# Seven block products for the dilated q and k, the short convolution's projection and the layer-embedding gates

### What does this kernel compute?

```python
def short_conv_mixer(h, w_in, w_conv, w_out):
    gate_b, gate_c, xin = jnp.split(h @ w_in, 3, axis=-1)
    y = gate_b * causal_depthwise_conv(gate_c * xin, w_conv)
    return y @ w_out

def dilated_attention_mixer(h, positions, w_qkv, w_o):
    g_, hh, dh = 3, 8, 128
    qkv = (h @ w_qkv).reshape(b_, s_, 3, g_ * hh, dh)
    q = partial_rotary(qkv[:, :, 0], positions)
    k = partial_rotary(qkv[:, :, 1], positions)
    v = qkv[:, :, 2]
    ...

for i in range(2):
    hn = rmsnorm(h, norm_mix[i])
    mixed = (short_conv_mixer, dilated_attention_mixer)[i](hn, ...)
    h = h + mixed
    h = h + jnp.square(jax.nn.relu(rmsnorm(h, norm_mlp[i]) @ mlp_w_up[i])) @ mlp_w_down[i]
    ple_gate = jax.nn.sigmoid(rmsnorm(h, norm_ple[i]) @ ple_w_gate[i])
    h = h + ple_gate * (p[i] @ ple_w_proj[i])
return rmsnorm(h, norm_final)
```

### What was edited?

The 12 pairs of tiles of the convolution's projection, the 4 pairs of each gate and the 3 pairs (q and k of a group) of each dilated head become seven block products. VectorE combines them; in the dilated heads GpSimd makes the weight sums, in three places, and VectorE rotates from SBUF instead of PSUM. The convolution works on unscaled tiles and multiplies by the norm's factor (and its square) later. The products with the layer embedding are evicted by ScalarE and stand between the gate's block products. In the first layer the gate columns are computed ahead of the values, with a 32-column stationary and a gather, and the later constants are loaded behind the first weights. In the local attention the values of the last two heads are computed inside the last two heads' work. The waits for the last outputs are dropped at the end of three stages. The diff, cut:

```diff
+STAGES = [("up0", 22), ("down0", (4, 4, 3)), ("up1", 22), ("down1", (4, 4, 3)), ("sc_in", 12), ("mup0", 16),
+          ("mdown0", (4, 4, 4, 4)), ("ple0", 4), ("dil", 24), ("mup1", 16), ("mdown1", (4, 4, 4, 4)), ("ple1", 4)]
+STRASSEN, DOWN, _n, _e = {}, {}, 0, 0
+for _name, _size in STAGES:
+    if isinstance(_size, int):
+        STRASSEN[_name] = (len(STRASSEN), _n, _e, _size // 2)
+        _n, _e = _n + _size, _e + _size
+    else:
+        DOWN[_name] = (len(DOWN), _n, _e, _size)
+        _n, _e = _n + 4 * len(_size), _e + 4
...
+    m["PRODQ"] = [psl[:, 1, 0:256], psl[:, 0, 768:1024], psl[:, 0, 0:256], psl[:, 0, 256:512], psl[:, 0, 512:768],
+                  psd[:, 512:768], psl[:, 1, 512:768]]
...
-            load(m["const"][:, CONST_FIRST:], a["const"][:, CONST_FIRST:], s.const_rest)
...
-            cols_phase("even_qk", ew, 2, first_free=lambda sl: None)
+            cols_phase("even_qk", ew, 2, first_free=lambda sl: None,
+                       then=lambda: load(m["const"][:, CONST_FIRST:], a["const"][:, CONST_FIRST:], s.const_rest))
...
+            sp.wait_ge(s.cleared, 4)
+            load(m["WG"][:, :, 0:16], ew.rearrange("(k p) n -> p k n", p=P)[:, :, EVEN_GATES:EVEN_GATES + 16], s.wg_in)
             for sl in range(2):
                 half_done("even_qk")(sl)
                 fill_values(ew, sl, EVEN_V)
-            load(m["WG"], ew.rearrange("(k p) n -> p k n", p=P)[:, :, EVEN_GATES:EVEN_GATES + 16], s.wg_in)
...
-            def strassen(name, width, of):
+                if over:
+                    pe.wait_ge(s.u_out, 2 * (ev + 4))
+
+            def strassen(name, width, of, over=True, between=None, own=None):
...
+                    if between is not None:
+                        between(4 * i + 2 * sl)
                     four(m6, ws["21-11"], b11_12, lambda j: 8 + 3 * j + 3)
+                    if between is not None:
+                        between(4 * i + 2 * sl + 1)
...
-            values(BUFS["even_v"], m["WV"], FILLS["even_v"])
+                    if t == 0 and behind_first is not None:
+                        behind_first()
+
             pe.wait_ge(s.wg_in, 16)
-            for t in range(NT):
-                last = steps(psd[:, t * 16:(t + 1) * 16],
-                             [(H[:, k, t * P:(t + 1) * P], m["WG"][:, k, :]) for k in range(KD)])
+            for u, v in parts(T):
+                for k in range(KD):
+                    j = k % 4
+                    last = mm(psd[32 * j:32 * j + 32, u:v], m["WG"][:, k, :], H[:, k, u:v], start=(k < 4), stop=(k >= 4))
             last.then_inc(s.g_raw, 1)
 
+            def gates():
+                pe.wait_ge(s.g_act, 1)
+                for t in range(NT):
+                    last = mm(psd[:, t * 16:(t + 1) * 16], m["GR"][:, t * P:(t + 1) * P], m["sel16"], start=True, stop=True)
+                last.then_inc(s.g_raw, 1)
+
+            values(BUFS["even_v"], m["WV"], FILLS["even_v"], behind_first=gates)
...
+            values(BUFS["odd_v"] + 3, m["WV1"], width=2 * P)
...
+            def late_values(h, t0, t1):
+
+                if t0 == 0:
+                    pe.wait_ge(s.v1_in, 64)
+                    pe.wait_ge(s.a_ln, 2 * H_ODD)
+                    pe.wait_ge(s.a_raw, H_ODD + h + 2)
+                c = (h - (H_ODD - 2)) * P
+                for t in range(t0, t1):
+                    last = steps(psd[:, t * P:(t + 1) * P],
+                                 [(H[:, k, t * P:(t + 1) * P], WC[0][:, k, c:c + P]) for k in range(KD)])
+                last.then_inc(s.a_lin, 1)
...
-                down_phase(f"mdown{l}")
-                f, b = FILLS[f"ple{l}"], BUFS[f"ple{l}"]
+                down_phase(f"mdown{l}", over=False)
+                name = f"ple{l}"
                 pe.wait_ge(s.ple_in, 48 * (l + 1))
 
-                for i in range(2):
-                    for sl in range(2):
-                        pe.wait_ge(ring_full[sl], 32 * (f + i + 1))
-                        for n in range(2):
-                            c = b + 4 * i + 2 * sl + n
-                            ch = 4 * i + 2 * sl + n
-                            product(0, c, [(WC[sl][:, k, n * P:(n + 1) * P], H[:, k, :]) for k in range(KD)], LAT,
-                                    norm_of=f"ple{2 + l}" if c == b else None)
-                            product(1, c, [(m["WP"][k][:, ch // 2, ch % 2 * P:ch % 2 * P + P], m["PE2"][:, k, :])
-                                           for k in range(2)], LAT)
-
-            f, b = FILLS["sc_in"], BUFS["sc_in"]
-            for u in range(len(SC_ORDER) // 2):
-                pe.wait_ge(ring_full[u % 2], 32 * (f + u // 2 + 1))
-                for n in range(2):
-                    product(n, b + u, [(WC[u % 2][:, k, n * P:(n + 1) * P], H[:, k, :]) for k in range(KD)], LAT,
-                            norm_of="mix2" if u == n == 0 else None)
+                def projection(c, out):
+                    steps(out, [(m["WP"][k][:, c // 2, c % 2 * P:c % 2 * P + P], m["PE2"][:, k, :]) for k in range(2)])\
+                        .then_inc(s.ple_m, 1)
+
+                def later(q):
+                    if q < KD - 2:
+                        if q == 0:
+                            pe.wait_ge(s.n_rs, NORMS.index(f"ple{2 + l}") + 1)
+                        pe.wait_ge(s.ple_out, KD * l + q + 2)
+                        projection(q + 2, psc[:, 0:LAT])
+
+                projection(0, psc[:, 0:LAT])
+                pe.wait_ge(s.u_free, 3 * STRASSEN[name][2])
+                projection(1, psc[:, LAT:1024])
+                strassen(name, LAT, f"ple{2 + l}", between=later, own=KD * l)
+
+            strassen("sc_in", LAT, "mix2", over=False)
...
+            st, base, ev, _ = STRASSEN["dil"]
+            (b12_22, b21_11, b11_22, b21_22, b11_12), weights, _ = m["STR"]["dil"]
+            m1, m2, m3, m4, m5, m6, m7 = m["PRODQ"]
+            B11, B22 = H[:, 0:KD:2, 0:256], H[:, 1:KD:2, 256:LAT]
+
             def dil_head(h, before):
-                def qk(g, n):
-                    if n == 0:
-                        pe.wait_ge(ring_full[g % 2], 32 * (f + 3 * h + g // 2 + 1))
-                    product(n, b + 5 * h + g, [(WC[g % 2][:, k, n * P:(n + 1) * P], H[:, k, :])
-                                               for k in range(KD)], LAT,
-                            norm_of="mix3" if before is None and g == n == 0 else None)
+                def slot(g):
+
+                    n, e = base + 3 * h + g, ev + 3 * h + g
+                    raw, ws, first = WC[g % 2], weights[g], before is None and g == 0
+
+                    def four(out, lhs, rhs, ready):
+
+                        for j in range(4):
+                            if first and ready is None:
+                                pe.wait_ge(s.h_new, H_COUNT["mix3"] - KD + 2 * j + 2)
+                            elif first:
+                                pe.wait_ge(s.u_bs, 20 * st + ready(j))
+                            last = mm(out, lhs[:, j, :], rhs[:, j, :], start=(j == 0), stop=(j == 3))
+                        last.then_inc(s.u_m, 1)
+
+                    def raw_products():
+
+                        pe.wait_ge(s.u_copy, 2 * e)
+                        if g == 0:
+                            pe.wait_ge(buf_free[0], b + 2 * h)
+                        four(m3, raw[:, 0:KD:2, 0:P], b12_22, lambda j: 2 * j + 1)
+                        four(m4, raw[:, 1:KD:2, P:2 * P], b21_11, lambda j: 2 * j + 2)
+
+                    pe.wait_ge(ring_full[g % 2], 32 * (f + 3 * h + g // 2 + 1))
+                    if first:
+                        for q in range(2):
+                            pe.wait_ge(buf_free[q], b)
+                    else:
+                        raw_products()
+                    pe.wait_ge(s.u_ws, n + 1)
+                    pe.wait_ge(s.u_free, 3 * e - 1)
+                    four(m5, ws["sum"][:, :, 0:P], B22, None)
+                    if before is not None and g:
+                        dil_values(before, 2 * g - 1)
+                    if before is not None and g < 2:
+                        dil_turn(before, 2 * g)
+                    four(m2, ws["sum"][:, :, P:2 * P], B11, None)
+                    if first:
+                        raw_products()
+                    pe.wait_ge(s.u_free, 3 * e)
+                    if g == 0:
+                        pe.wait_ge(buf_free[1], b + 2 * h)
+                    four(m1, ws["11+22"], b11_22, lambda j: 8 + 3 * j + 1)
+                    if before is not None and g < 2:
+                        dil_values(before, 2 * g)
+                    pe.wait_ge(s.u_out, 2 * e)
+                    four(m7, ws["12-22"], b21_22, lambda j: 8 + 3 * j + 2)
+                    four(m6, ws["21-11"], b11_12, lambda j: 8 + 3 * j + 3)
+                    if before is not None and g < 2:
+                        dil_turn(before, 2 * g + 1)
+                    return e
 
                 def v_tiles(u, par, c, tiles_of):
```

(199 more changed lines are left out.)

266 lines of the change are left out of this document (146 added, 120 removed).

### What does the profiler show before the change?

The page is one execution under the profiler, slowest core; times in us unless marked ns, Lnnn a source line. Parts: engine busy times, 40 slices in busy tenths (PEclk is TensorE's granted clock), DMA queues, the critical chain, the costliest instruction groups (busy, mean ns, idle before and its releaser), DMA issues.

```text
span 4358.6 us, 44794 instructions
## 1 busy us (share of the span) xinstructions
PE 4157.6 (95%) x17300; PEld 2837.3 (65%) x17300; DVE 1832.2 (42%) x3089; ACT 773.9 (18%) x1232; POOL 625.1 (14%) x576
## 2 busy tenths in 40 slices
PE   8999988898999999998899999999999999999998
PEld 4556567764555554554788844888656766668884
DVE  1023356624444631442556423654443343346543
ACT  2133344412111001552110000000111111110001
POOL 0027754520000300000002000220000000011200
PEclk9899999999999999999999999999999999999999
DMA  4244400011222123111232222232222222222221
GB/s 166 68 137 137 141 20 1 5 45 48 58 58 58 56 69 64 39 33 36 77 87 85 80 77 78 87 101 87 75 63 58 63 63 58 63 72 87 97 87 58
DMA packets 389673, 309.39 MB, mean 71 GB/s; under 512 B 23984, under 2 KB 358192, under 8 KB 389424
## 3 DMA queue, kind: packets, MB, share of 16 engines
q1 hardware_dynamic: 389552, 307.72, 22.9%
HBM read 305.59 MB, written 2.10 MB: 71 GB/s over the span
## 4 chain that ended last, share of the span: by engine, by line
PE 90%; DVE 5%; ACT 2%; issue 1%; DMA 1%; SPq 1%; POOL 0%; ACTq 0%; DVEq 0%
PE ps_lin L693 26%; PE ps_lin L802 14%; PE ps_lin L740 9%; PE ps_d L802 7%; PE ps_lin L676 5%; PE ps_d L740 4%; PE ps_c L802 3%; PE ps_lin L897 3%; PE ps_d L676 2%; PE ps_c L740 2%; PE ps_d L1185 2%; PE ps_lin L1097 2%; PE ps_c L676 1%; PE ps_lin L1076 1%; PE ps_lin L1204 1%
## 5 line engine op out<-in xcount | busy, mean ns | idle before, releaser
L693 PE MATMUL ps_lin<-hid_in,ring 128*128 128x512 f32 (+1 forms) x2176 | 871.1, 557 | 13.5 <-DMA ring<-in_even_w_in 5.0
L693 PEld LDWEIGHTS ps_lin<-hid_in,ring 128*128 128x128 f32 x2176 | 411.1, 191 | 440.4 <-issue 414.8
L693 PE MATMUL ps_lin<-mixed,ring 128*128 128x512 f32 (+1 forms) x640 | 251.2, 555 | 7.2 <-DVE mixed L2250 5.3
L802 PE MATMUL ps_lin<-hid_in,mixed 128*128 128x384 f32 (+1 forms) x704 | 206.4, 446 | 25.1 <-ACT hid_in L1480 25.1
L2548 POOL TENSOR_TENSOR rstd<-square 128x512 f32<-128x512 f32 (+1 forms) x10 | 14.7, 1474 | 1421.4 <-ACT square L1464 1421.4
L740 PE MATMUL ps_lin<-arena,ring 128*128 128x256 f32 (+1 forms) x864 | 214.1, 401 | 0.0
L693 PEld LDWEIGHTS ps_lin<-mixed,ring 128*128 128x128 f32 x640 | 122.7, 192 | 135.2 <-issue 122.5
L802 PE MATMUL ps_lin<-arena,ring 128*128 128x384 f32 (+1 forms) x704 | 197.0, 433 | 0.0
L802 PE MATMUL ps_d<-arena,mixed 128*128 128x384 f32 (+1 forms) x704 | 196.7, 432 | 0.0
L802 PEld LDWEIGHTS ps_lin<-hid_in,mixed 128*128 128x128 f32 x704 | 136.7, 196 | 87.9 <-issue 20.4
L740 PEld LDWEIGHTS ps_lin<-arena,ring 128*128 128x128 f32 x864 | 164.1, 190 | 41.2 <-issue 0.2
(11 more groups left out here) (429 smaller groups left out, 6729.5 us busy)
## 6 DMA issues: line engine op xcount, KB each, us to landing
ring<-in_ffn_w_in SPq DMA_DIRECT2D x88, 512.0 KB, 4.6
resid<-in_ada_w SPq DMA_DIRECT2D x20, 2048.0 KB, 7.9
ring<-in_mlp_w_up SPq DMA_DIRECT2D x64, 512.0 KB, 4.5
ring<-in_mlp_w_down SPq DMA_DIRECT2D x64, 512.0 KB, 4.4
ring<-in_attn_w_qkv SPq DMA_DIRECT2D x48, 512.0 KB, 4.8
ring<-in_ffn_w_out SPq DMA_DIRECT2D x32, 512.0 KB, 4.2
ring<-in_even_w_in SPq DMA_DIRECT2D x28, 512.0 KB, 4.7
ring<-in_sc_w_in SPq DMA_DIRECT2D x24, 512.0 KB, 4.5
```

The costliest lines, as they stand in the source:

```text
L693: last = mm(psl[:, par, u:v], lhs, rhs[:, u:v], start=(j == 0), stop=(j == len(pairs) - 1))
L802: last = mm(out, lhs[:, j, :], rhs[:, j, :], start=(j == 0), stop=(j == 3))
```

### How long did it take before?

| | |
|---|---|
| median of 3 runs | 4359.92 us |
| profiled execution | 4360.37 us, span 4358.6 us |
| mean granted TensorE clock | 0.98 |
| TensorE (PE) busy | 4157.6 us, 95% |
| VectorE (DVE) busy | 1832.2 us, 42% |
| ScalarE (ACT) busy | 773.9 us, 18% |
| GpSimd (POOL) busy | 625.1 us, 14% |
| chain that ended last | PE 90%, DVE 5%, ACT 2% |

### What happened to the run time?

New time over old: 0.9825, so faster.

The changed kernel takes 4281.24 us (median of 4 runs, 4279.88 to 4283.12) against 4358.52 us for the one before (4352.44 to 4361.44) beside it: ratio 0.9825, 95% interval 0.9808 to 0.9842, so about 77 us less. The profiled execution has a span of 4278.6 us.

A forecast was written before the change was run, and what follows sets the result against it. The prediction took TensorE to bound the kernel where the change acts. Its terms, 72 + 15 + 11 + 5 - 34 = 69 us saved, with a little more for dropped waits, gave 4286 us, range 4255 to 4314.

The forecast's parts named there:

- 44 pairs of output tiles, 1.63 us each, 72 us: Convolution's projection (12 pairs), two gates (8), dilated heads (24): seven block products, 12.0 us a pair against 13.7, save 72 us.
- 34 us of charges: Losses set against the gains: 16 us for four new stage starts, 6 for the gates' ends, 12 for the dilated heads.
- Stage starts, 16 us: Four new stage starts, where sums of weights and inputs must be made first, were charged 16 us.
- The dilated heads, 12 us: Dilated heads: VectorE must combine before it rotates while GpSimd makes weight sums beside it; charged 12 us.
- The gates' ends, 6 us: Ends of the two gate stages: expected to become longer, charged 6 us.
- 5 us for waits dropped between stages: Between stages: dropped waits were to give a little more than the 69 us sum, making the forecast 4286 us.
- The forecast's way to end slower: Dilated heads: VectorE and GpSimd chain, 5 us stall in each of 24 slots, 120 us, about 4394 us; slower 0.03.
- First layer, 15 and 5 us: First layer: gate chain computed ahead of the values gains about 15 us; first weights fetched earlier, 5 us.
- 11 us from the local heads: Last two local-attention heads: about 20 us of value instructions move into holes of 6.5 and 4.0 us; 11 us gained.

### Why was the prediction right, and where its terms were off?

The forecast was 4286 us, range 4255 to 4314; measured were 4281 us.

**The main cause.** TensorE sets the time, and the change takes 83 us from its busy time, while its idle time stays near 200 us. Seven block products of 256 columns replace eight of 512: in the convolution's projection TensorE issues 507 instructions of 256 columns in 109 us (215 ns each) where it issued 255 of 512 (427 ns). With single parts undone, the kernel took 23.7 us more (dilated q and k direct), 17.0 us more (convolution direct), 8.6 us more (gates direct), 24.9 us more (first layer as it was) and 10.6 us more (values of the last two local heads moved back). Together that is 84.7 us, of 77 measured, each with up to 10 us of uncertainty. By these, 49 of the 85 us are block products and 36 come from the first layer and the local heads; where the stages start in the two timelines, it is 43 and 33 of 80 us.

**44 pairs of output tiles, 1.63 us each, 72 us.** The price of the products was right. The same operation in two heads in the middle of the dilated stage, changed kernel and kernel before:

```profile
3366.29 0.87 PE L1384 MATMUL ps_c<-const,arena 128*128 128x128 f32 x6 [0.58 <-DVE arena L2741]
3438.13 0.88 PE L1384 MATMUL ps_c<-const,arena 128*128 128x128 f32 x6 [0.51 <-DVE arena L2741]
```

```profile
3346.94 0.82 PE L1321 MATMUL ps_c<-const,arena 128*128 128x128 f32 x6
3422.99 0.82 PE L1321 MATMUL ps_c<-const,arena 128*128 128x128 f32 x6
```

A head of three pairs went from 76.05 to 71.84 us, 1.40 us a pair, and the 0.7 us that a head lacks of 3 x 1.63 us are near the 0.4 to 0.8 us for which TensorE now waits once in a head. The convolution's stage gained 17.2 us with 12 pairs, 1.43 us each with its start.

**34 us of charges: 16 for four stage starts, 6 for the gates' ends, 12 for the dilated heads.** By the timelines 72 - (17.2 - 1.7 + 27.2 + 0.4) = 29 us were lost, so the sum was near. Two of its three parts were not, and that their errors offset each other is luck.

- Stage starts, 16 us: about 15 us, but nearly all in one place. The convolution lost 2.4 us (19.6 less 17.2). The start of the dilated stage lost 12: TensorE waits 7.5 us for the first inputs instead of 4.1, and the first head takes 74.5 us, where 70.4 us as before less 4.9 us for its three pairs would be 65.5. First matmul of the second head, changed kernel and kernel before (the first head begins at 3141.96 and 3193.66):

```profile
3216.41 3.62 PE L1412 MATMUL ps_lin<-hid_in,ring 128*128 128x256 f32 x16
```

```profile
3264.03 7.03 PE L693 MATMUL ps_lin<-hid_in,ring 128*128 128x512 f32 x16
```

- The dilated heads, 12 us: the seven behind the first lost 3 to 5 us. The charge was meant for VectorE's combining in the heads; what was lost in this stage was lost at its start.
- The gates' ends, 6 us: 11 us, the term that was too small. The last two tiles leave together through VectorE, ScalarE and GpSimd, so TensorE waits 5.8 us for the sum of squares instead of 1.6, and takes 3.8 us for the next four matmuls instead of 2.3, at the end of both gates. Of the 13 us that the eight pairs save, about 2 are left: with the dilated q and k direct and the gates as block products, the first gate stage was 1.8 us shorter than before, the second 0.3. With direct gates instead, the wait was 1.6 us again and the kernel 8.6 us slower, of which the traces explain 4.6.

**5 us for waits dropped between stages.** The terms add up to 69 us, which would be 4291 us; the forecast took off 5 more for these waits. TensorE's wait of 0.5 us in front of each gate is gone, and the timelines show little beyond that: 0.7 us in front of the second gate, and as much in front of the first without the wait that has two values (below).

**VectorE beside GpSimd.** The forecast's way to end slower was a chain of the two in the dilated heads, 5 us of stall for each of 24 pairs. TensorE waits 0.4 to 0.8 us once in a head of three pairs instead, and whether GpSimd has a part in that was not tried. The two do slow each other at the start of the stage. There the input operations take 2.2 us each beside GpSimd's weight sums and 1.1 us without; when GpSimd waits for them, the start is 4.0 us shorter and the kernel took 4277.9 us. The Trainium skill says of this (SBUF — State Buffer, "Who interferes with whom") that a VectorE instruction with two SBUF inputs contends with a GpSimd instruction that reads SBUF. The trace agrees: operations with both tensors in SBUF went from 1.1 to 2.2 us and from 0.42 to 1.48 us, and GpSimd's own from 1.26 to 2.09 us.

**First layer, 15 and 5 us.** The forecast gave 15 us to computing the gate columns ahead of the values and 5 us to earlier weights. By the timeline it is 20.6 us where the heads start and 24.3 us at the end of that layer, by undoing both 24.9 us: 4 to 5 us more than forecast. The split was wrong. Earlier weights remove the wait for them (5.0 us), but TensorE then waits 3.2 us for its inputs, so the first product starts only 1.8 us earlier. The gate columns were worth more: the heads start another 18.8 us earlier. The forecast counted the 7.4 us of idle time and the half clock, but not that the columns themselves became cheaper: 15.5 us before, a part of it at half clock, and 2.8 us with a gather of 1.4 us after.

**11 us from the local heads.** 9.1 us by the timeline, 10.6 us by undoing. About 20 us of products went there, and half of that found room.

**What stays open.** A wait for weight sums in the MLP's down projection took either about 1.5 or 3.2 us in the profiled executions, in kernels that share that code: 3.2 and 1.5 us in the two MLPs of the kernel before, 1.5 twice in the changed kernel, 3.2 twice with direct gates, and 3.1 or 3.2 and 1.5 with the convolution direct or with the values moved back. The 16 instructions behind it take 5.4 us instead of 3.7 where it is long. Why it has two values was not tried. In the profiled execution with direct gates the two long waits cost about 3.4 us, most of what remains of the 8.6; of the 80 us between the timelines of the two kernels one such wait is about 1.7.

### What carries over to other kernels?

Where TensorE is the bound, count instructions and columns: a cheaper product pays nearly its full price in the middle of a long stage, and the losses stand at the stage's ends. Two stages of four pairs kept about 2 of their 13 us, because two results leave at once at the last tile and the next stage's norm waits for them; twelve pairs in one stage kept seven eighths. Before moving sums to a free engine, look at which operations of the critical path it will run beside, and start it behind them. Look at the clock together with an idle stretch: in the first layer it was already at half in front of the hole, behind the end of a gate it fell in the wait itself, and both made the next matmuls dearer.

### What did the runs show of the hardware?

The granted clock of TensorE fell to 0.50, the lower of its two levels (1.2 and 2.4 GHz), at two kinds of places. Behind the 5.8 us of idle time at the end of the first gate (first stretch, changed kernel) two matmuls of 512 columns took 2.05 us; behind 1.6 us of idle time (second, kernel before) the clock was 1.00 and they took 1.12 us. In the first layer of the kernel before (third) it fell while TensorE was busy all the time, with the gate columns, 16 moving columns at a time, ahead of the idle time there.

```profile
3130.70:3134.50 3.80, 3.75 (x4) 1.17 (x4) 0.00 (x0) 0.72 (x1) 3.80 (x3) 0.50 0.00 0
```

```profile
3187.20:3189.60 2.40, 2.25 (x4) 0.59 (x4) 0.56 (x1) 1.79 (x2) 0.01 (x1) 1.00 1.09 310
...
176.00:178.00 2.00, 2.00 (x17) 2.00 (x17) 0.00 (x0) 0.00 (x0) 0.00 (x0) 0.84 1.08 358
```

Sixteen products with a stationary of 32 columns, sent to four column groups (32 instructions of 512 columns), took 2.79 us in the changed kernel:

```profile
127.48 2.79 PE L938 MATMUL ps_d<-hid_in,arena 128*32 128x512 f32 x32
```

The kernel before has the same columns with 16 moving columns at a time, 96 instructions that took 15.51 us, a part of them at half clock:

```profile
171.89 15.51 PE L676 MATMUL ps_d<-arena,hid_in 128*128 128x16 f32 x96
```

VectorE and GpSimd slow each other when both read SBUF: an operation of VectorE with two tensors of 128x512 in SBUF took 1.1 us alone and 2.2 us beside GpSimd's sums, and GpSimd's sums of 128x512 took 1.26 us alone and 2.09 us then.
